# Where the band heads' outputs are split, which PSUM banks take the turned tiles, and one head a step sooner, in a hybrid attention layer

## What was changed

The second bank for turned tiles and the second bank for the products with V change places (3 and 2). The two turn banks alternate from the first `kb_turn` in V7 on instead of from the last V's turn. The second `kb_turn` moves two steps back, behind the turn of QB0 (a step sooner) and the first turn of head 7. The second turn of V7, the product of band head 7, and all of sparse head 8 up to its product move a step sooner; head 8's `scale` and second turn move two steps sooner. The split of the band heads' outputs (`b_split` y) moves from nine steps behind V7 to the start of PG3. The odd sparse heads' probabilities go to `kb` instead of `y_f`, and the wait of head 9's `exp` follows: the second `kb_turn` instead of the low part of that split. The load of `ln_g`, which goes over `kb` and `vb`, waits for the last odd head's turn.

```diff
--- before.py
+++ after.py
@@ -124,7 +124,7 @@
 RING = 4
 PV_BANK, TURN_BANK, SCORE_BANK = 7, 6, 4
 BANK_OF, DONE_AT, PREVIOUS = {}, {}, {}
-LATE_RING, PV_BANK_2, TURN_BANK_2 = 2, 2, 3
+LATE_RING, PV_BANK_2, TURN_BANK_2 = 2, 3, 2
 _count, _last, _ring = 0, {}, 0
 for _b in BLOCKS:
     _n = 2 if kind(_b) in "KV" else 1
@@ -177,11 +177,11 @@
         elif what == "V":
 
             spare = k1 + 1 if n == 0 else end[b]
-            stages += [(end[b], ("v_evac", n)), (spare + 2 - (n == H_A - 1), ("v_turn", n, 0)), (spare + 3 + (0 < n < H_A - 1), ("v_turn", n, 1))]
+            stages += [(end[b], ("v_evac", n)), (spare + 2 - (n == H_A - 1), ("v_turn", n, 0)), (spare + 3 + (0 < n < H_A - 1) - (n == H_A - 1), ("v_turn", n, 1))]
             first, late = (k1 + 4, 0) if n == 0 else (start[b] + 1, 1)
             stages += [(first, ("scores", n)), (first + 1, ("least", n)), (first + 2, ("exp", n)), (first + 3, ("norm", n)), (first + 3, ("scale", n)),
                        (first + 4, ("turn", n, 0)), (first + 5 + late, ("turn", n, 1))]
-            at = v1 + 3 if n == 0 else end[b] + 6
+            at = v1 + 3 if n == 0 else end[b] + 6 - (n == H_A - 1)
             stages += [(at, ("pv", n)), (at + 1, ("pv_sum", n))]
         else:
             if what != "PLE":
@@ -192,7 +192,7 @@
                 stages += [(end[b] + 1, ("sigmoid", b)), (end[f"PLE{n}"] + 2, ("gate", b))]
             if what[0] == "Q":
 
-                stages.append((start["V7"] + 5 if b == "QB0" else end[b] + (7 if b == "QB1" else 4), ("block_turn", b)))
+                stages.append((start["V7"] + 4 if b == "QB0" else end[b] + (7 if b == "QB1" else 4), ("block_turn", b)))
     heavy = [start[b] + i for b in BLOCKS if kind(b) in "KV" and number(b) >= 2 for i in range(8)]
     heavy = [n for i, n in enumerate(heavy) if i % 4 != 3][:2 * ROUNDS]
     assert len(heavy) == 2 * ROUNDS
@@ -201,13 +201,13 @@
     stages.append((heavy[-1] + 2, ("pick_mask",)))
     e = end["V7"]
     v7 = start["V7"]
-    stages += [(v7 + 3, ("kb_turn", 0)), (v7 + 4, ("kb_turn", 1)), (e + 1, ("b_split", "v")), (e + 9, ("b_split", "y"))]
+    stages += [(v7 + 3, ("kb_turn", 0)), (v7 + 6, ("kb_turn", 1)), (e + 1, ("b_split", "v")), (start["PG3"], ("b_split", "y"))]
     for i in range(H_B):
-        at = e + 3 + B_PERIOD[0] * i // B_PERIOD[1]
+        at = e + (3 + B_PERIOD[0] * i // B_PERIOD[1] if i else 2)
 
         sooner = 1 if i == H_B - 1 else 0
-        stages += [(at + n - sooner * (what in ("y_hi", "y_lo")), (what, H_A + i)) for what, n in B_STAGES.items()]
-        stages += [(at + n, ("turn", H_A + i, r)) for r, n in enumerate(B_TURNS)]
+        stages += [(at + n - sooner * (what in ("y_hi", "y_lo")) - (i == 0 and what == "scale"), (what, H_A + i)) for what, n in B_STAGES.items()]
+        stages += [(at + n - (i == 0 and r), ("turn", H_A + i, r)) for r, n in enumerate(B_TURNS)]
     assert at + B_STAGES["pv"] <= end["OA3"]
     for n, stage in sorted(stages, key=lambda s: s[0]):
         put(n, *stage)
@@ -235,7 +235,7 @@
     return TURNS.index(stage)
 
 
-FIRST_LATE_TURN = TURNS.index(("v_turn", H_A - 1, 0))
+FIRST_LATE_TURN = TURNS.index(("kb_turn", 0))
 
 
 def second_bank(n):
@@ -523,7 +523,7 @@
 
     def prob_of(head):
 
-        return y_f if head >= H_A and head % 2 else prob
+        return kb if head >= H_A and head % 2 else prob
 
     def y_parts(k):
         at = slice(B_AT["y"] + k * P, B_AT["y"] + (k + 1) * P)
@@ -646,7 +646,8 @@
                     toep_load(number(b))
                 if b == "OB0" and s == (2, 0):
 
-                    pool.wait_ge(b_lo, len(b_parts))
+                    pool.wait_ge(b_lo, b_parts.index("v") + 1)
+                    pool.wait_ge(turned, turn_no("turn", H_A + H_B - 1, 1) + 1)
                     pool.dma_start(ln_g, io["ln_g"].partition_broadcast(P)).then_inc(ln_in, 16)
                     pool.wait_ge(pick_mask_ok, 1)
                     pool.wait_ge(low_ok, H_A)
@@ -959,7 +960,7 @@
                     if h > H_A + 1:
                         act.wait_ge(turned, turn_no("turn", h - 2, 1) + 1)
                     elif h == H_A + 1:
-                        act.wait_ge(b_lo, b_parts.index("y") + 1)
+                        act.wait_ge(turned, turn_no("kb_turn", 1) + 1)
                     else:
                         act.wait_ge(turned, turn_no("v_turn", max(h - 1, 0), 1) + 1)
                     if h:
```

## The program it belongs to

```python
def chunk_relpos_attention(q, k, v, rel_bias):          # group A: 8 heads, 9 chunks of 64 keys each
    ...
    s = jnp.einsum('bnqhd,bnkhd->bnhqk', qc, kb).astype(jnp.float32) * (Dh ** -0.5)
    ...
    s = s + bias.astype(jnp.float32)[None, None]
    s = jnp.where((key_chunk >= 0)[None, :, None, None, :], s, NEG)
    pr = jax.nn.softmax(s, axis=-1).astype(v.dtype)
    o = jnp.einsum('bnhqk,bnkhd->bnqhd', pr, vb)
    return o.reshape(Bn, S, H * Dh)

def indexed_sparse_attention(q, k, v, q_idx, k_idx, w_idx, topk):   # group B: 8 heads, one K and V
    ...
        dots = jnp.einsum('bqhd,bsd->bqhs', qib, k_idx).astype(jnp.float32) * (D_IDX ** -0.5)
        score = jnp.einsum('bqh,bqhs->bqs', wib.astype(jnp.float32) * (H_IDX ** -0.5), jax.nn.relu(dots))
        score = jnp.where(admissible[None], score, NEG)
        top_val, top_idx = lax.top_k(score, topk)
        ...
        s = jnp.einsum('bqhd,bqkd->bhqk', qb, k_sel).astype(jnp.float32) * (HEAD_DIM ** -0.5)
        s = jnp.where(sel_valid[:, None], s, NEG)
        pr = jax.nn.softmax(s, axis=-1).astype(v.dtype)
        return jnp.einsum('bhqk,bqkd->bqhd', pr, v_sel)
    ...

def hybrid_layer(x, p_i, rope_h, rope_i, w_in, b_in, rel_bias, w_out, w_ple, w_pg, b_pg, ln_g, ln_b, topk):
    ...
    proj = x @ w_in + b_in
    qa, ka, va, ga, qb, kb, vb, gb, qi, ki, wi = jnp.split(proj, SPLIT_IDX, axis=-1)
    ya = chunk_relpos_attention(...)
    ...
    yb = indexed_sparse_attention(qb, kb, vb, qi, ki, wi, topk)
    y = jnp.concatenate([ya * jax.nn.silu(ga), yb * jax.nn.silu(gb)], axis=-1) @ w_out
    ple = jax.nn.sigmoid(x @ w_pg + b_pg) * (p_i @ w_ple)
    return layer_norm(ALPHA * x + y + ple, ln_g, ln_b)
```

## Baseline

| quantity | value |
| --- | --- |
| time, median of 3 runs | 584.96 us (583.72 to 588.07) |
| the profiled execution's own time | 584.28 us |
| its span, slowest core (core 5) | 582.2 us |
| spans of the 8 cores | 575.0 to 582.2 us |
| TensorE matmul busy | 559.0 us, 96% |
| VectorE busy | 430.3 us, 74% |
| ScalarE busy | 276.6 us, 48% |
| GpSimd busy | 109.2 us, 19% |
| share of TensorE in the chain that ended last | 87% |
| idle of TensorE for `pv` (L853) behind a low part of the turned probabilities, core 5, 400 us on | 4.3 us, once |
| the same on cores 1 and 2 | 1.9 and 3.1 us, once each |
| idle of TensorE for a turn (L775) behind a low part, cores 1, 2 and 5, 400 us on | 1.5 us, once each |

### Its profile

How to read it: one execution, slowest core, us unless ns; L and a number is a source line. 1 busy time by engine, 2 the same in 40 slices (tenths; PEclk the granted TensorE clock), 3 DMA queues, 4 the chain that set the end, 5 groups by cost and what they waited for, 6 DMA issues and landing times.

```text
span 582.2 us, 8642 instructions; the slowest of 8 cores (575.0 to 582.2 us)
## 1 busy us (share of the span) xinstructions
PE 559.0 (96%) x3340; PEld 513.7 (88%) x3340; DVE 430.3 (74%) x649; ACT 276.6 (48%) x394; POOL 109.2 (19%) x80
## 2 busy tenths in 40 slices
PE   6999999999999999999999999999897999999993
PEld 5999999778999989989989989989886788888882
DVE  3677673995435787686688677776479789999997
ACT  4554422685532262262253262262257577686680
POOL 2000620005323016015016025028004100100000
PEclk9899999999999999999999999999999799999997
DMA  8767783999123147256268267164069998999811
GB/s 224 246 185 228 236 170 107 274 326 274 65 74 100 37 159 245 94 163 225 73 176 247 75 178 244 40 209 144 36 202 321 295 362 265 262 328 343 310 60 72
DMA packets 32584, 111.74 MB, mean 192 GB/s; under 512 B 3888, under 2 KB 6336, under 8 KB 32160
## 3 DMA queue, kind: packets, MB, share of 16 engines
q1 hardware_dynamic: 30240, 102.32, 55.8%
q0 software_dynamic: 2304, 8.88, 5.6%
HBM read 110.13 MB, written 1.05 MB: 191 GB/s over the span
## 4 chain that ended last, share of the span: by engine, by line
PE 87%; DVE 6%; DMA 3%; issue 2%; ACT 1%; SPq 0%; DVEq 0%; ACTq 0%
PE banks L661 78%; PE banks L775 3%; PE banks L856 3%; DMA x_home<-in_w_slabs 1%; DVE slab_lo L1023 1%; DMA raw<-in_x_t 1%; PE banks L857 1%; PE banks L820 1%; PE banks L821 1%; DVE row L1325 0%; DVE row L1315 0%; ACT slab_hi L876 0%; DVE score L1211 0%; DVE gate_rows L543 0%; DVE banks L1145 0%
## 5 line engine op out<-in xcount | busy, mean ns | idle before, releaser
L876 ACT CAST slab_hi<-raw 128x1024 fp32r<-128x1024 f32 (+2 forms) x135 | 127.4, 957 | 77.0 <-PE banks L661 56.7
L1023 DVE TENSOR_TENSOR slab_lo<-raw,slab_hi 128x1024 fp32r<-128x1024 f32 (+2 forms) x107 | 113.3, 1074 | 24.7 <-ACT slab_hi L876 15.7
L661 PE MATMUL banks<-slab_hi,x_hi 128*128 128x512 f32 (+3 forms) x330 | 125.7, 381 | 1.1 <-DVE slab_lo L1023 1.1
L661 PE MATMUL banks<-slab_hi,x_lo 128*128 128x512 f32 (+3 forms) x330 | 122.5, 371 | 0.0
L661 PE MATMUL banks<-slab_lo,x_hi 128*128 128x512 f32 (+3 forms) x330 | 122.1, 370 | 0.0
L661 PE MATMUL banks<-x_hi,slab_hi 128*128 128x384 f32 (+1 forms) x512 | 120.7, 312 | 0.1
L661 PE MATMUL banks<-x_hi,slab_lo 128*128 128x384 f32 (+1 forms) x512 | 119.2, 309 | 0.0
L661 PE MATMUL banks<-x_lo,slab_hi 128*128 128x384 f32 (+1 forms) x512 | 119.2, 309 | 0.0
L625 POOL TENSOR_TENSOR slab_lo<-raw,slab_hi 128x1024 fp32r<-128x1024 f32 x28 | 67.8, 2439 | 249.0 <-ACT slab_hi L876 249.0
L661 PEld LDWEIGHTS banks<-x_hi,slab_hi 128*128 128x128 f32 x512 | 79.9, 188 | 0.9 <-issue 0.4
L661 PEld LDWEIGHTS banks<-x_hi,slab_lo 128*128 128x128 f32 x512 | 79.3, 188 | 0.0
(11 more groups left out here) (198 smaller groups left out, 720.6 us busy)
## 6 DMA issues: line engine op xcount, KB each, us to landing
raw<-in_w_slabs SPq DMA_DIRECT2D x119, 512.0 KB, 5.6
x_home<-in_w_slabs SPq DMA_DIRECT2D x40, 512.0 KB, 8.8
row<-in_w_slabs SPq DMA_DIRECT2D x13, 512.0 KB, 5.6
raw<-in_x_t SPq DMA_DIRECT2D x11, 512.0 KB, 4.7
bias_row<-in_b_rows POOLq DMA_DIRECT2D x13, 256.0 KB, 6.8
row<-in_x_t SPq DMA_DIRECT2D x4, 512.0 KB, 5.5
raw<-in_w_first SPq DMA_DIRECT2D x12, 164.0 KB, 4.3
toeplitz<-in_toep POOLq DMA_DIRECT2D x8, 128.0 KB, 4.9
```

Of the source, the lines that this page charges most:

```text
L661: last = nc.tensor.matmul(o, ll if p == 2 else lh, rl if p == 1 else rh, start=first and p == 0 and opens, stop=final and p == 2 and closes)
L876: last = nc.scalar.copy(h, raw_of(n)[:, at])
L1023: last = nc.vector.tensor_tensor(l, raw_of(n)[:, at], f(h), ALU.subtract)
```

## On the chip

Change in run time: -0.8%.

The changed kernel took 581.45 us (median) beside 585.41 us for the kernel before; the ratio is 0.992, with a 95% interval of 0.9898 to 0.9943. The medians are over all 14 runs of each kernel, while the ratio leaves out the runs in which a die ran at a lower clock, so the two don't agree exactly. By the ratio the change is 4.7 us faster (3.3 to 6.0 us), where 6.6 us was forecast. The profiled execution took 579.74 us, its cores' spans are 572.5 to 577.6 us (before: 575.0 to 582.2 us), and core 2 is the slowest.

The account below looks back on a forecast made before the run. TensorE was taken to bound the kernel; gains of 1.5 us (turn bank), 4 us (head 8's wait) and 1.3 us (clock) sum to 6.8 us, against some 0.3 us lost, giving 578.4 us, range 575.3 to 582.3.

Parts of the forecast that it names:

- faster by over 1%: Outcome class for the whole kernel's time, given a chance of 0.56, beside 0.41 for within 1%.
- The turn bank: Head 7's first turn at 420 us: its 1.55 us wait for the only turn bank goes, worth 1.5 us.
- Head 8's wait: Head 8's product at 448.2 us: its 4.26 us wait goes or leaves up to 1 us, counted as 4 us.
- The clock behind it: Behind head 8's idle stretch: work at half speed cost 1.2 us or more, counted as 1.3 us gain.
- What was given back: Busy DMA engines from 446 to 460 us and the split moved into busy VectorE time: some 0.3 us on TensorE.
- The way to the other side: From 447 us on: late slabs, TensorE waits also behind the moved split, new clock falls; ends at about 587 us.

## Afterwards

### Why the prediction was right in its direction and too large in its size

The prediction was 578.4 us, 6.6 us below 584.96; the kernel took 581.45 us, and the ratio of 0.992 (0.9898 to 0.9943) is 4.7 us. The time lay in the range of 575.3 to 582.3 us, but "faster by over 1%", to which it gave the larger chance, didn't come.

In what follows a head's product is its product with V, and the means are over the 8 cores, from the starts of TensorE's products in the two profiles, unless a run is named.

**The main cause of the gain** is that TensorE no longer stands still twice. Ahead of head 8's product it had waited 1.85 to 4.57 us (mean 3.35) for the low part of the turned probabilities, and ahead of head 7's first turn 1.55 us for the only turn bank; both waits are gone on all 8 cores, and so is the clock fall behind the first of them. **The main cause of what was given back** is a wait that took its place one head later: the product of head 9 now waits 0 to 2.89 us (mean 1.70).

**The turn bank: 1.5 us forecast, about 1.3 us measured.** The wait of 1.55 us went, V7's own turn now waits 0.58 us, and 1.3 us is left by TensorE's starts. What the step missed is that the slab loads also wait for the end of V7. With the banks changed alone on the kernel before, they went out 1.7 us sooner, head 8's wait was 0.70 us in the mean beside 2.37 us in a profile of the kernel before on another chip with as low a clock, and the ratio was 0.9939.

**Head 8's wait: 4 us forecast, 3.35 us in the mean and 4.3 us on the core read.** The prediction sized the term by one core, the slowest. It said that a shorter wait on another core didn't matter because that core ended sooner. After the change another core was the slowest (2 instead of 5), and it was the one with the longest new wait. From head 7's first score product to the end of the last product the change gives 3.7 us in the mean and 5.0 us from the longest to the longest.

**The clock behind it: 1.3 us forecast, about 2.1 us measured.** From head 8's product to head 9's the kernel before took 15.00 us in the mean where the same work takes 12.92 us at the full clock. The changed kernel ran it at the full clock on all 8 cores: 0.99 to 1.00 from 446 to 460 us instead of 0.76 on core 5. The Trainium skill ("TensorE: Matmul & The Clock Gate", section "What's actually happening") says that a gate sets TensorE's clock by how busy it has been of late. The first pair of traces agrees: behind the wait the kernel before stood at 0.50 for 2 to 6 us on every core, and the changed kernel on none. A second pair, profiled on another chip, agrees too: 0.50 for 2 to 7 us on the five cores with waits of 1.71 us and more before, and on none after.

That second pair shows a fall of another kind as well, with the change and without it. In both kernels the granted clock stood at 0.81 for up to 15 us at a time, with TensorE busy without a gap and its 128x512 products starting 0.26 us apart instead of 0.23. In the changed kernel such a stretch lay at 450 to 464 us on two cores, and they came to head 9's product some 2 us later for it. There the change gained only 2.4 us by TensorE's starts, and the ratio was 0.9949. What brings the 0.81 about, these runs don't show.

**What was given back: 0.3 us forecast, about 3 us measured. This is the step that failed.** The prediction asked whether slabs would come late and whether the moved split would be felt. It didn't ask what the next head's product would find when TensorE arrived there without the pause. It found three things:

- Head 9's low part, late by 1.70 us in the mean. It stands in VectorE's order behind the adding of GB1's row, and that waits for a bias row that GpSimd loads only after 7.4 us of rotating QB1's row, and that was used 9.5 us after its issue on core 2 (449.04 to 458.58 us). VectorE stood there 1.42, 0, 1.61, 1.66, 0.95, 0.83, 1.51 and 0 us on cores 0 to 7, a mean of 1.0 us. With the banks and the split changed but the old steps kept, head 9's wait was this idle time less 0.3 to 0.4 us on each core that had any.

  With the bias row's load ahead of the rotation the idle time was gone on all cores of two runs, and on the six cores that came to head 9's product as soon as in the first pair the wait was 0.31 us in the mean. (The other ten didn't wait but for one with 0.55 us; the 0.81 clock had slowed TensorE there, and in the changed kernel it let 7 of 8 cores through without a wait too.)

  The remaining 0.7 us of the 1.70 was there already at head 8's low part: from it to head 9's VectorE takes 16.05 to 16.14 us on every core, this idle time left out, and 0.92 us of that it stands for a slab's high part from ScalarE. On core 1 it began 33.85 us behind head 7's first score product, and head 9's product didn't wait; on core 7 it began 0.8 us later, and the product waited 1.00 us without any idle time for the bias row. It began at 33.8 to 34.2 us on the three cores on which ScalarE had waited 1.7 to 1.9 us for slabs ahead of head 8's product, and at 34.3 to 34.9 us on the five with 2.9 to 4.3 us. So late slabs probably have a share in it, which no run separates.
- The moved split. Between the products of heads 11 and 12 and of heads 12 and 13, where it now falls, TensorE took 12.55 and 13.87 us before and takes 12.93 and 14.23 us now, 0.74 us in all. With the split moved alone the same stretches took 12.92 and 14.23 us. VectorE has 19 of 20 us of work there, so a wait for it is the likely way; only 0.21 us of it is on record as one, at head 12's product on core 1.
- A fall to half speed behind head 9's wait on two of the eight cores (3 and 5), 1.5 us each, 0.4 us in the mean.

In VectorE's queue a wait holds up all that stands behind it: on core 2 it stood 1.61 us ahead of GB1's row at 458.58 us, and head 9's low part came at 461.86 us and its product at 462.60, 2.89 us late. The Trainium skill says the same ("PSUM — Partial Sum Buffer", section "Engine vs sequencer instructions"): the queues of ScalarE, VectorE and GpSimd are strict FIFO. The trace agrees twice, for the bias load behind GpSimd's rotation and for the low part behind VectorE's wait.

**The sum by terms, in means over the cores:** 1.3 us for the bank, 3.35 for head 8's wait and 2.1 for the clock make 6.7 us, where 6.8 was forecast. Less 1.70, 0.75 and 0.4 us and some 0.15 us that no row accounts for, it is 3.7 us.

**The way to the other side** that the prediction named, late slabs and new waits all along, had a true core: a new wait of the old kind did come. But it came at one product per core and not all along, and most of it was for a bias row; TensorE itself got no new wait for slabs, though late slabs probably had a share in how late VectorE was.

Moving the split alone bought nothing: on the kernel before it took 1.4 us off head 8's wait (measured against a profile from another chip), put 0.97 us on head 9's, and the ratio was 1.0003 (0.9971 to 1.0035). The part that carries most of the gain can't be named from the times, since the banks alone (0.9939), banks and split (0.9936), all but the banks (0.9961) and the whole change (0.9949 on the chip of that last run) have intervals that overlap. How much time the early bias row saves is open for the same reason.

### What to carry to other kernels

When a pause on the engine that sets the time goes away, look at the next place where that engine asks the slower engines for something, and read how early their part was there; what was early by less than the pause will be the new wait. Follow it back through the queues: here a small load stood behind 7.4 us of arithmetic on the engine that issues it, and nobody had seen it as long as the pause covered it. Size such a term on every core and not on the slowest alone, since the slowest is another one afterwards.

### What the runs showed of the hardware that was not expected

TensorE's clock had a third level beside 1.00 and 0.50: 0.81, in stretches of up to 15 us in which TensorE's records show it busy without a gap, with 128x512 products 0.26 us apart instead of 0.23 (0.43 at 0.50). On the two chips of the experiments it made up some 30 of the 100 us from 100 to 200, a mean of 0.94, and in the first pair of profiles no stretch of it occurred there; the kernel before took 595.1 us on one of those two and 585.0 us in its first runs, 1.7% less. Neighbouring cores (0 and 1, 2 and 3, and so on) had it in the changed kernel at the same us of their spans. The length of a wait didn't decide alone whether the clock fell to 0.50 behind it: behind head 9's product it did after waits of 1.84 us on cores 3 and 5 and didn't after waits of 2.05, 2.89 and 2.32 us on cores 0, 2 and 6. A load of 256 KB issued at 449 us with the DMA engines 0.96 to 1.00 busy was used 9.5 us after its issue, while its median over the whole kernel is 8.5 us to landing, and 6.8 us in the kernel before.
